# One order for dilated and dense attention, and dense values with the exponentials as weights

**Profiler page.** The page is one execution under the profiler, slowest core; times in us unless marked ns, Lnnn a source line. Parts: engine busy times, 40 slices in busy tenths (PEclk is TensorE's granted clock), DMA queues, the critical chain, the costliest instruction groups (busy, mean ns, idle before and its releaser), DMA issues.

```text
span 1472.9 us, 23222 instructions; the slowest of 8 cores (1456.0 to 1472.9 us)
## 1 busy us (share of the span) xinstructions
PE 1277.1 (87%) x7064; PEld 608.6 (41%) x7064; DVE 578.1 (39%) x1002; ACT 741.1 (50%) x1358; POOL 297.7 (20%) x320
## 2 busy tenths in 40 slices
PE   2868888888886777777689999998999999999998
PEld 2434444344442334444333333344444444444443
DVE  6425445544551144988621111155421421421420
ACT  3535655556555767656589999933310310310310
POOL 4142151152230131665230101132100000000000
PEclk9989999999997777877799999999999999999999
DMA  9963954855449753333458464479901002002001
GB/s 198 186 84 88 153 91 109 156 85 106 70 77 134 141 155 95 116 93 107 109 93 158 93 121 106 122 203 259 175 29 72 15 30 72 15 30 72 15 29 57
DMA packets 112534, 151.57 MB, mean 103 GB/s; under 512 B 40192, under 2 KB 84224, under 8 KB 111648
## 3 DMA queue, kind: packets, MB, share of 16 engines
q1 hardware_dynamic: 83136, 109.23, 32.8%
q0 software_dynamic: 29280, 40.87, 15.8%
HBM read 130.03 MB, written 45.96 MB: 119 GB/s over the span
## 4 chain that ended last, share of the span: by engine, by line
PE 70%; DVE 8%; ACT 7%; issue 6%; DMA 5%; SPq 2%; another core or an unknown queue 1%; DVEq 0%; ACTq 0%; POOL 0%; POOLq 0%
PE pp L921 15%; PE pp L931 15%; PE pp L848 9%; PE pp L883 8%; PE pp L715 4%; PE pp L902 4%; PE pp L701 4%; PE pp L723 3%; DMA arena<-arena 2%; DMA rd_d<-arena 2%; PE pp L787 2%; PE pp L861 2%; ACT arena L976 1%; ACT arena L980 1%; ACT arena L1062 1%
## 5 line engine op out<-in xcount | busy, mean ns | idle before, releaser
L1062 ACT ACTIVATE arena<-pp,arena 128x1024 bf16<-128x1024 f32 (+7 forms) x384 | 297.3, 928 | 57.5 <-PE pp L848 50.9
L1088 ACT ACTIVATE arena<-pp 128x512 f32<-128x512 f32 x128 | 76.5, 598 | 315.3 <-PE pp L921 313.6
L921 PE MATMUL pp<-arena 128*128 128x512 bf16 x1024 | 223.5, 381 | 0.0
L931 PE MATMUL pp<-arena 128*128 128x512 bf16 x1024 | 221.7, 379 | 0.0
L848 PE MATMUL pp<-arena 96*128 96x512 bf16 (+3 forms) x640 | 193.1, 371 | 32.1 <-DMA arena<-vb_d 11.5
L883 PE MATMUL pp<-arena 128*65 128x512 bf16 (+3 forms) x640 | 192.3, 369 | 27.2 <-DVE arena L1293 17.4
L1453 POOL TENSOR_TENSOR arena<-arena 64x512 bf16<-64x512 f32 x64 | 87.9, 1373 | 322.3 <-DMA arena<-rd_d 316.3
L921 PEld LDWEIGHTS pp<-arena 128*128 128x128 bf16 x1024 | 100.7, 98 | 121.9 <-issue 2.4
L931 PEld LDWEIGHTS pp<-arena 128*128 128x128 bf16 x1024 | 100.2, 98 | 120.8
L1357 DVE TENSOR_TENSOR arena<-arena 128x512 bf16<-128x512 f32 x128 | 88.6, 692 | 136.6 <-ACT arena L1088 136.6
L1293 DVE TENSOR_TENSOR arena<-arena 128x128 bf16<-128x128 bf16 x128 | 41.4, 329 | 196.8 <-ACT arena L1062 196.7
(11 more groups left out here) (151 smaller groups left out, 1465.5 us busy)
## 6 DMA issues: line engine op xcount, KB each, us to landing
arena<-xr SPq DMA_DIRECT2D x48, 512.0 KB, 8.3
arena<-w_ff POOLq DMA_DIRECT2D x16, 1024.0 KB, 15.2
arena<-rd_d SPq DMA_DIRECT2D x32, 256.0 KB, 3.6
h_d<-arena SPq DMA_DIRECT2D x16, 512.0 KB, 10.0
arena<-h_d SPq DMA_DIRECT2D x16, 512.0 KB, 3.5
out<-arena SPq DMA_DIRECT2D x16, 512.0 KB, 2.6
vf_d<-arena SPq DMA_DIRECT2D x128, 32.5 KB
va_d<-arena SPq DMA_DIRECT2D x8, 520.0 KB
```

The source lines that it names most:

```text
L921: mm = e.matmul(ps[b], lhsT=W13[:, kk, f * 128:(f + 1) * 128], rhs=hnT4[:, c, kk, :], start=(kk == 0), stop=(kk == 7))
L931: mm = e.matmul(ps[b], lhsT=hid3[:, f, j * 128:(j + 1) * 128], rhs=w2_rows(f)[:, half * 512:(half + 1) * 512], start=(f == 0), stop=(f == 31))
L1062: e.activation(out=pf[:, i0 * 128:1024], in_=pairs[p][:, i0 * 128:1024], func=AF.Exp, scale=rkB3[:, n, h:h + 1]).then_inc(e_done, 1)
L1088: e.activation(out=rl[n % 2], in_=ps[b], func=AF.Relu).then_inc(free[b], 1)
```

**Timings so far.**

- time, 3 runs: 1471.74, 1468.03, 1470.37 us
- span of the profiled execution, slowest core: 1472.9 us (the page gives no separate time for it; the three times beside it are those above)
- spans of the 8 cores: 1456.0 to 1472.9 us
- granted TensorE clock, mean of a core: 0.931 to 0.941
- busy: PE, DVE, ACT, POOL: 1277.1, 578.1, 741.1, 297.7 us
- chain that ended last: PE 70%, DVE 8%, ACT 7%, DMA 5%

**Computes.**

```python
xn = rms_norm(h, norm_mix_g)
qa, ka, va, c_q, c_kv, k_rope = split(xn @ w_in)          # 512, 512, 512, 768, 256, 32
# A: 8 heads of 64, query t attends to keys t - d*j, j = 0..w/d, for (w, d) in
#    (128, 1), (512, 4), (2048, 16), with a relative-position bias; one softmax over all three
out_a = dilated_attention(rms_norm(qa), rms_norm(ka), va, rel_bias)
# B: 8 heads, queries and keys of 64 + 32 (rotary), values of 64, from low-rank latents
qb, kb, vb = ...
out_b = softmax(causal(qb @ kb.T / sqrt(96))) @ vb
h = h + concat(out_a, out_b) @ w_o
h = h + relu(rms_norm(h, norm_ffn_g) @ w_ff1) ** 2 @ w_ff2
```

**Patch.** The dilated groups no longer stand between the dense heads of M = 0 and M = 1: heads 4 to 10 of the dense list (four of M = 0, three of M = 1) and all dilated groups are merged in proportion to their columns. The value matmuls of dense groups take each 128x128 block of exponentials as the stationary operand and the 65 value columns as the moving one, so that queries lie on partitions. The sums are divided straight from PSUM by a reciprocal and a multiply on VectorE; for each pair of heads TensorE transposes 8 blocks back ("tq"), and VectorE copies them ("tc"). Values follow scores by four groups instead of three. Dilated sums are divided as before. The bias tables are loaded for one head at a time, and the weight loads ("w") start at head 11.

```diff
-def order_attention(O, tiles, lag):
-
-
-    groups = []
-    for kind, load, M, h, units in tiles:
-        f = O.nth("f")
-        for k, unit in enumerate(units):
-            groups.append((kind, load, M, h, f, unit, k == 0, k == len(units) - 1))
+DENSE_FIRST, DENSE_MIXED = 4, 11
+
+
+def attention_groups():
+
+
+    def groups_of(tiles):
+        out = []
+        for f, (kind, load, M, h, units) in enumerate(tiles):
+            tile = [(kind, load, M, h, f, unit, k == 0, k == len(units) - 1) for k, unit in enumerate(units)]
+            out += [tile] if kind == "f" else [[g] for g in tile]
+        return out
+
+    def columns(gs):
+        cols = 0
+        for kind, load, M, h, f, unit, first, last in gs:
+            cols += 160 + (8 * (128 - unit[1]) if kind == "f" else 1024 - 256 * unit[0] if kind == "n" else 128 * (8 - unit[1]))
+        return cols
+
+    dense = [("b", h, 0, h, units_b(0)) for h in range(8)] + [("b", 8 + h, 1, h, units_b(1)) for h in range(8)]
+    dilated = []
+    for p in range(4):
+        dilated += [("f", p, rt, p, FAR) for rt in range(4)]
+        dilated += [("n", p, M, p, units_near(M)) for M in range(4)]
+    b, a = groups_of(dense), groups_of(dilated)
+    before_mix = [g for g in b if g[0][1] < DENSE_FIRST]
+    mixed = [g for g in b if DENSE_FIRST <= g[0][1] < DENSE_MIXED]
+    after_mix = [g for g in b if g[0][1] >= DENSE_MIXED]
+    out = [g[0] for g in before_mix]
+    total = [sum(columns(g) for g in x) for x in (a, mixed)]
+    done, at = [0, 0], [0, 0]
+    while at[0] < len(a) or at[1] < len(mixed):
+        w = 0 if at[1] == len(mixed) or at[0] < len(a) and done[0] * total[1] <= done[1] * total[0] else 1
+        unit = (a, mixed)[w][at[w]]
+        out += unit
+        done[w] += columns(unit)
+        at[w] += 1
+    return out + [g[0] for g in after_mix]
...
+def order_attention(O, groups, lag):
+    dilated = [k for k, g in enumerate(groups) if g[0] != "b"]
+    mix = range(dilated[0], dilated[-1] + lag + 3)
     last_use = {}
     free_for = {}
     out_of = {}
-    turns = {"b": 0, "n": 0, "f": 0}
+    recent = list(SPB)
+
+    def take(k):
+        p = next(x for x in recent if x in (SPA if k in mix else SPB))
+        recent.remove(p)
+        recent.append(p)
+        return p, last_use.get(p)
+
+    def turn_back(end, k):
+        t = O.nth("tq")
+        p, ready = (3, last_use.get(3)) if end else take(k + lag + 2)
+        last_use[p] = ("t", t + 1)
+        O.add("tq", t, p, ready)
+        O.later(1 if end or p < 2 else 2, lambda: O.add("tc", t, p))
...
-        banks = SPB if kind == "b" else SPA
-        p = banks[turns[kind] % len(banks)]
-        turns[kind] += 1
-        ready = last_use.get(p)
+        p, ready = take(k)
         last_use[p] = ("e", k + 1)
         out_of[k] = p
         O.add("S", kind, k, load, M, h, unit, first, p, ready)
...
+        a = "b" if kind == "b" else "a"
         if first:
-            p = 2 if kind == "b" else 3 - f % 2
-            free_for[f] = (p, last_use.get(p))
-            last_use[p] = ("o", f + 1)
-        p, ready = free_for[f]
+            p = 2 if kind == "b" else 3
+            free_for[a] = (p, last_use.get(p))
+            last_use[p] = ("q", 2 * f + 2) if kind == "b" else ("o", f + 1)
+        p, ready = free_for[a]
         if kind != "f" or last:
             O.add("PV", kind, k, load, M, h, f, unit, first, last, p, ready)
-        if last:
-            if kind == "f":
-                O.add("of", f, k, p, M)
-            else:
-                d = O.nth("d")
-                O.add("oc", kind, f, k, p, M, d)
-                end = k == len(groups) - 1
-                O.later(1 if end else 10 if kind == "b" else 5, lambda: O.add("rc", d))
-                O.later(3 if end else 18 if kind == "b" else 14, lambda: O.add("fm", kind, d, M, h))
+        if kind == "b" and (last or unit[0] == lo_last[M]):
+            O.add("oq", f, int(last), k, p)
+        if last and kind == "b":
+            end = k == len(groups) - 1
+            if h % 2:
+                O.later(1 if end else 3, lambda: turn_back(end, k))
+        elif last and kind == "f":
+            O.add("of", f, k, p, M)
+        elif last:
+            d = O.nth("d")
+            O.add("oc", f, k, p, M, d)
+            O.later(9, lambda: O.add("rc", d))
+            O.later(16, lambda: O.add("rb", d))
+            O.later(24, lambda: O.add("fm", d, M, h))
...
-for _k, _tile in enumerate([("b", 1, 0), ("b", 1, 0), ("b", 2, 0), ("b", 2, 0), ("b", 3, 0), ("b", 3, 0), ("b", 4, 0)]):
-    bring(_tile, ("lp", 0, _k))
-for _k, _tile in enumerate([("b", 5, 0), ("b", 5, 0), ("b", 6, 0), ("b", 6, 0), ("b", 7, 0), ("f", 0, 0), ("f", 0, 2)]):
-    bring(_tile, ("lp", 1, _k))
-for _p in (2, 3):
+for _k, _tile in enumerate([0, 0, 0, 1, 1, 2, 2]):
+    bring(("b", _tile, 0), ("lp", 0, _k))
+for _p in (1, 2, 3):
     for _k, _tile in enumerate([("f", 0), ("f", 0), ("f", 1), ("f", 2), ("f", 3), ("n", 0), ("n", 1)]):
         bring((_tile[0], _p - 1, _tile[1]), ("lp", _p, _k))
 for _h in range(4, 8):
     bring(("b", _h - 3, 0), ("lb", _h))
-bring(("n", 3, 0), ("lb", 8))
-bring(("n", 3, 1), ("lb", 9))
+bring(("b", 7, 0), ("lb", 8))
+for _h in range(8, 15):
+    bring(("b", _h, 1), ("lb", _h + 1))
 bring(("b", 15, 1), ("lx",))
-for _k, _tile in enumerate([("b", 2, 0), ("b", 3, 0), ("b", 6, 0), ("b", 7, 0)]):
-    bring(_tile, ("lt", _k))
 for _k in range(2):
-    bring(("b", 4, 0), ("tn", 0, _k))
-    bring(("b", 6, 0), ("tn", 1, _k))
-    bring(("f", 1, 1 + 2 * _k), ("tn", 2, _k))
-    bring(("f", 2, 1 + 2 * _k), ("tn", 3, _k))
-    bring(("b", 5 + _k, 0), ("tp", 0, _k))
+    bring(("b", 1 + _k, 0), ("lt", 0, _k))
+    bring(("f", 0, 2 * _k), ("lt", 1, _k))
+    for _p in (2, 3):
+        bring(("n", _p - 2, 1 + 2 * _k), ("lt", _p, _k))
+    bring(("b", 3, 0), ("tn", 0, _k))
+    bring(("n", 0, 2 * _k), ("tn", 1, _k))
+    for _p in (2, 3):
+        bring(("f", _p - 1, 1 + 2 * _k), ("tn", _p, _k))
+    bring(("b", 3, 0), ("tp", 0, _k))
     for _p in range(3):
         bring(("n", _p, 1 + _k), ("tp", _p + 1, _k))
-for _h in range(8):
-    bring(("b", 8 + _h, 1), ("w", _h))
-    if 0 < _h < 7:
-        bring(("b", 8 + _h, 1), ("lb", 9 + _h))
+for _g, _h in enumerate([11, 11, 12, 12, 13, 13, 14, 15]):
...
-                        for lo, hi in halves(i0):
-                            stop = last or (lo < 4 and n == lo_last[M])
-                            mm = e.matmul(ot[0:65, lo * 128:hi * 128], lhsT=head_buf(load)["V"][:, n, :],
-                                          rhs=pf[:, lo * 128:hi * 128], start=first, stop=stop)
+                        for i in range(i0, 8):
+                            if first and i % 4 == 0:
+                                if ready and ready[0] == "q":
+                                    q.wait_ge(oq_done, ready[1] - 1 + i // 4)
+                                else:
+                                    pair_ready(q, ready)
+                            mm = e.matmul(ot[:, i * 128:i * 128 + 65], lhsT=pf[:, i * 128:(i + 1) * 128],
+                                          rhs=head_buf(load)["V"][:, n, :], start=first and i % 4 == 0,
+                                          stop=last or (i < 4 and n == lo_last[M]))
                         mm.then_inc(pv_done, 1)
+                elif k == "tq":
+                    _, t, p, ready = t
+                    pair_ready(q, ready)
+                    q.wait_ge(oq_done, 4 * t + 4)
+                    pst = ps[2 * p].bitcast(BF16)
+                    for i in range(8):
+                        mm = e.transpose(pst[:, i * 128:(i + 1) * 128], obq3[t % 2][:, i, :], ident)
+                    mm.then_inc(tq_full, 1)
...
                 q.wait_ge(e_done, n_groups)
-                q.wait_ge(fm_done, 2 * n_div if i >= 8 else 2 * (n_div - 8))
+                q.wait_ge(fm_done, 2 * n_div)
+                q.wait_ge(tq_done, 8 if i >= 8 else 4)
                 q.wait_ge(wo_in, 32)
                 q.wait_ge(free[b], u)
...
+                elif k == "oq":
+                    _, b, half, g, p = t
+                    q.wait_ge(pv_done, g + 1)
+                    q.wait_ge(oq_done, 2 * b + half - 1)
+                    if b >= 4:
+                        q.wait_ge(tq_full, b // 2 - 1)
+                    src = r3(pairs[p], 128)[:, 4 * half:4 * half + 4, :]
+                    e.reciprocal(out=small[:, 8 + 4 * half:12 + 4 * half], in_=src[:, :, 64]).then_inc(rr_done, 1)
+                    q.wait_ge(rr_done, 2 * b + half + 1)
+                    e.tensor_tensor(out=obq3[b // 2 % 2][:, 4 * half:4 * half + 4, (b % 2) * 64:(b % 2) * 64 + 64],
+                                    in0=src[:, :, 0:64],
+                                    in1=small[:, 8 + 4 * half:12 + 4 * half].unsqueeze(2).to_broadcast([128, 4, 64]),
+                                    op=ALU.mult).then_inc(oq_done, 1)
+                elif k == "tc":
+                    _, n, p = t
```

(95 more changed lines are left out.)

1 line of the change is left out of this document (added).

**Estimate beforehand.** ScalarE was taken as the limit only in attention's last part, with nothing saturated before it. The merge was to save 65 us (305 to 240), weight loads to cost 5, the rest about neutral: 1410 us, range 1370 to 1455.

**Effect.** Slower: a run takes 5.0% more time than it did.

The changed kernel takes 1542.49 us (median of 4 runs) against 1469.20 us before: 1.0495 times as long, 95% interval 1.0475 to 1.0514. The profiled execution took 1544.08 us, its span is 1542.5 us. One of the timed executions lay 8% above the others, with one die at a lower clock; such executions are left out of every ratio here, and where a profiled one was such, only the cores of its other die are read.

What follows compares the result with a forecast made beforehand.

Steps and rivals of the forecast that it cites:

- I estimate 240 us: Merged four M = 0 heads, dilated groups and three M = 1 heads: some 305 us before, 240 after, saving 65 us.
- 42 + 79 + 78 = 199 us: Exponentials on ScalarE in the merged stretch: four M = 0 heads, dilated groups, three M = 1 heads, about 199 us.
- 376 us of all exponentials: All exponentials of attention together on ScalarE, summed as 297.3 + 79.0 us.
- 130 idle us on ScalarE: ScalarE idle for some 130 of attention's 505 us, which the merge was to act on.
- Only two score pairs: Merged stretch: given with costly dilated values and a clock not always full as reason for 240 us against 199 us of exponentials.
- 65 us of the forecast: Saving expected from the merge: some 305 us of dense heads and dilated groups falling to 240 us.
- The new value matmuls are near neutral on PE: Dense values: four matmuls with new weights, 200 to 240 ns, replace 512 columns at about 213 ns.
- The way to the other side: Value matmuls at 80 ns or more, or clock 0.7 in dense heads: 65 us lost, merge gain gone, about 1510 us; slower 0.11.
- The copy after a dense head: Copy of sums after each dense head, 4.2 us of PE's wait in 200 us, was to go.
- The turning back: Turning back eight times was to cost about as much as the removed copy after each dense head saved.
- The 5 us for weight loads squeezed into five heads: Last five dense heads: a loss of 5 us allowed for weight loads squeezed into them.

**Why the prediction was wrong.**

Forecast were 1410 us, a saving of 60; measured were 1542.49, a loss of 73.

**The main cause is a chain through the tiles that hold the exponentials, which the forecast did not look for.** The change issues the value matmuls four groups behind their scores instead of three, with six tiles for exponentials, and leaves two PSUM pairs for the scores of the whole merged stretch (dense heads 4 to 10 and all dilated groups). Each exponential then waits for value matmuls that PE runs last in its turn, behind scores that had themselves waited for an exponential. With this distance set back from four to three, and nothing else changed, the kernel took 1481.99 us: 60 of the 73 us (by the ratios to the kernel before on the same chip, 1.0495 and 1.0077, 62). The merged stretch fell from 351 to 298 us, and ScalarE's idle time in it from 118 to 69.

The distance alone does not do it. In the old order, with the new value form and values four groups behind, the kernel took 1.0035 times the time before with three score pairs in the dense parts, and 1.0225 times with two. Two pairs alone do not do it either, in the merged order: the kernel with a distance of three, at 1.0077, has the same two. The old order with two pairs and a distance of three was not run.

**The second cause is a stall at the start that was not in the sum.** In the fourth dense head VectorE, which takes its work in order, stood 21 us before the table copies for DMAs, with a mask multiply behind them that the dense values needed; PE stood 22.6 us. With the merge begun one head later and the tables spread at its start, on top of the distance of three, the kernel took 1457.09 us, 25 us less than with the distance alone and 1% less than before.

**The step that failed was "I estimate 240 us" for the merged stretch, which took 351.** It had two faults.

- *The exponentials.* They were put at 42 + 79 + 78 = 199 us. These three terms were right (ScalarE's busy time before was 42.8, 78.9 and 79.3 us), but the 32 far groups, with 21.3 us, stand in none of them. In the changed kernel ScalarE is busy 233 us in the stretch. So 240 us left 7 us for waits, where there were 118. The same far groups are missing from the 376 us of all exponentials and from the 130 idle us on ScalarE worked out from them, which were 109.
- *The waits.* "Only two score pairs" is named as a reason for the step from 199 to 240 us, but no wait was followed through the order. ScalarE was busy 39.26 of 40 us in the last dense stretch before, with three score pairs and a distance of three; the merged stretch was taken as nearly as full with two pairs and four.

**The merge is worth far less than the 65 us of the forecast.** Even with both causes undone, the stretch takes 296 us against 309 before. These 13 us are not the merge's alone. With the new value form in the old order, and a distance of four, the same groups took 312 us, and some 12 of them were a wait for a table, of the kind of the second cause; without it that is about 300 us, an estimate, which leaves about 4 us for the merge.

**"The new value matmuls are near neutral on PE" held for the time, though their price was off.** Assumed were 50 to 60 ns each; eight of them took 0.41 us at full clock in a dense stretch, with one alone at 0.19 us that is (0.41 - 0.19) / 7 = 31 ns each. In the dense stretch behind the merge PE was busy 33 of 40 us where it had been 37, and the stretch took 137 us against 135, as ScalarE sets its time. With the value form alone in the old order the kernel took 1.0035 times the time before.

**The way to the other side had the sign right and named a wrong mechanism.** It gave about 1510 us, but its own terms, 65 us lost in the dense heads on top of the merge's 65 us of gain gone, add up to about 1540. That this is next to the measured 1542 is luck. It had the matmuls at 80 ns or more, or the shorter moving operand lower the clock of the dense heads outside the merge. The matmuls took 31 ns, and the clock of the last dense stretch was 0.96 (0.98 before). It fell in the merged stretch, 218 us at the lower level against 110, but that does not explain the loss. With 128 moving columns instead of 65 the lower level shrank to 134 us, and the kernel still took 1542.69 us (a ratio of 1.0427); with the old form of the values it shrank to 128 us, and the kernel took 1545.87 (1.0454). With the chain cut and no column added it was 119 us. And at the full level, too, a group of the stretch took 1.07 us, against 0.91 with the chain cut and 0.88 before. What the lower level adds on top of the chain was not separated. The Trainium skill, page "TensorE: Matmul & The Clock Gate", section "What's actually happening", says that the array's clock is throttled by default and that activity releases it, with 1.2 and 2.4 GHz as its levels. The trace agrees as far as it goes: its records hold the two levels only, and both runs with more streamed columns had more of the upper one.

**Smaller steps.** The copy after a dense head went. The turning back cost no visible time in the last stretch. The 5 us for weight loads squeezed into five heads were too much: that stretch lost 2 us.

**What to carry to other kernels.**

When work of two kinds is merged, count what they share before adding up busy times: here the merge took the third score pair away and the tiles' reuse distance went to its limit, and a gap on nearly every turn ate more than the merge could give. A producer that overwrites tile k-6 needs the reader of k-6 to be issued at least one turn before the scores it waits for; write down for each engine what runs last in a turn and who waits for it. Two engines that are both half idle, or a low clock, can be the sign of such a chain, so look at what ends the idle time: here the line named was that of the values, whose results the waiting instruction does not read.

The Trainium skill, page "Perfetto Trace Analysis", section "Optimization Strategy", says that a kernel whose busiest engine changes over time can gain from interleaving its regimes, and that the same gap repeated on the engine that should be full can mean too few buffers for the next tile. The runs agree with the second: the repeated gap cost 60 us. Of the first they show little: without that gap, and with the tables out of the way, the stretch took 13 us less than before, and by the estimate above only some 4 of them are the interleaving's.

**What the runs showed of the hardware that was not expected.**

A matmul that loads its own 128x128 weights for only 65 moving columns costs little more than its columns. At full clock eight of them took 0.41 us, 31 ns each behind the first, while their eight weight loads lay in the same half microsecond. Sixteen matmuls of 512 columns in the output projection took 3.45 us, 0.42 ns a column, by which 65 columns are 27 ns, an estimate.

```profile
960.87 0.50 PEld L932 LDWEIGHTS pp<-arena 128*128 128x128 bf16 x8
961.08 0.41 PE L932 MATMUL pp<-arena 128*128 128x65 bf16 x8
```

The Trainium skill, page "TensorE: Matmul & The Clock Gate", section "Wait — 56ns, not 53.3ns?", gives about 25 ns as the least distance of two matmul starts. The 31 ns here lie above it.

The bursts of sixteen far value matmuls nearly always meet the lower clock. One of the changed kernel, at the upper level, and one at the lower:

```profile
721.61 0.81 PE L915 MATMUL pp<-arena 128*65 128x112 bf16 x16 [1.06 <-DVE arena L1392]
...
650.38 1.39 PE L915 MATMUL pp<-arena 128*65 128x112 bf16 x16
```

Of the sixteen bursts on the slowest core, 15 lay at the lower level after and 14 before, each 1.36 to 1.39 us long. Why this burst and the lower clock meet so often was not tried.
